# Squares of the mixing norms added on GpSimd, and their two ones matmuls moved back

**Profiler page.** How to read it: one execution, slowest core, us unless ns; L and a number is a source line. 1 busy time by engine, 2 the same in 40 slices (tenths; PEclk the granted TensorE clock), 3 DMA queues, 4 the chain that set the end, 5 groups by cost and what they waited for, 6 DMA issues and landing times.

```text
span 2439.6 us, 49189 instructions; the slowest of 8 cores (2436.7 to 2439.7 us)
## 1 busy us (share of the span) xinstructions
PE 2360.9 (97%) x15840; PEld 1531.0 (63%) x15840; DVE 1830.5 (75%) x3732; ACT 1251.4 (51%) x2301; POOL 191.4 (8%) x357
## 2 busy tenths in 40 slices
PE   2999999999999999999999999999999999999997
PEld 1566666666666666666665666666666566666664
DVE  4787869987787877986678755887667875598756
ACT  1334336883434354887533334588534334468844
POOL 0110000000011000010001001000000100100000
PEclk9999999999999999999999999999999999999998
DMA  9847975673638894575494536345316253644413
GB/s 246 148 81 145 210 155 79 137 158 79 104 53 141 173 200 78 95 139 118 92 181 96 100 70 103 60 77 85 69 24 108 41 99 74 109 71 78 79 19 71
DMA packets 79722, 258.67 MB, mean 106 GB/s; under 512 B 9072, under 2 KB 21360, under 8 KB 79472
## 3 DMA queue, kind: packets, MB, share of 16 engines
q0 software_dynamic: 45792, 166.22, 42.7%
q1 hardware_dynamic: 33680, 89.31, 12.5%
HBM read 409.05 MB, written 12.65 MB: 173 GB/s over the span
## 4 chain that ended last, share of the span: by engine, by line
PE 90%; DVE 3%; ACT 2%; issue 2%; DMA 1%; SPq 1%; DVEq 0%; ACTq 0%
PE PS L508 90%; DVE segs L1022 1%; DMA xT<-xs 1%; ACT segs L781 1%; SPq L1568 1%; ACT L781 1%; ACT lns L781 0%; DVE xT L1019 0%; DVE xT L1022 0%; DVE big L1019 0%; DVE lns L1022 0%; DVEq L293 0%; DVE big L1022 0%; DVE lns L1019 0%; ACT hT L781 0%
## 5 line engine op out<-in xcount | busy, mean ns | idle before, releaser
L508 PE MATMUL PS<-hT,wsl 128*128 128x362 bf16 (+9 forms) x9312 | 1453.5, 312 | 48.3 <-ACT hT L781 41.2
L508 PEld LDWEIGHTS PS<-hT,wsl 128*128 128x128 bf16 x9312 | 903.9, 98 | 521.1 <-issue 58.7
L508 PE MATMUL PS<-big,wsl 128*128 128x298 bf16 (+6 forms) x3264 | 520.3, 311 | 0.0
L508 PEld LDWEIGHTS PS<-big,wsl 128*128 128x128 bf16 x3264 | 319.0, 98 | 163.5
L1022 DVE SCALAR_TENSOR_TENSOR segs<-segs,vecs_s 128x362 f32<-128x362 f32 (+5 forms) x528 | 305.6, 579 | 37.2 <-ACT segs L781 2.1
L781 ACT ACTIVATE segs<-PS,vecs_s 128x364 f32<-128x364 f32 (+14 forms) x456 | 249.0, 546 | 153.2 <-PE PS L508 118.0
L1022 DVE SCALAR_TENSOR_TENSOR big<-PS,vecs_s,segs 128x362 bf16<-128x362 f32 (+13 forms) x444 | 252.8, 577 | 94.2 <-PE PS L508 81.9
L781 ACT ACTIVATE segs<-segs,vecs_s 128x298 f32<-128x298 f32 (+5 forms) x528 | 295.8, 582 | 44.7 <-DVE segs L1022 21.5
L781 ACT ACTIVATE segs<-PS,hb 128x362 f32<-128x362 f32 (+6 forms) x288 | 157.0, 552 | 304.7 <-PE PS L508 271.2
L1497 POOL DMA_DIRECT2D wsl<-wstream x266 | 143.8, 541 | 1745.6 <-PE PS L508 1650.6
L1022 DVE SCALAR_TENSOR_TENSOR segs<-segs,PS 128x362 f32<-128x362 f32 (+6 forms) x192 | 98.4, 516 | 145.4 <-PE PS L508 124.3
(11 more groups left out here) (98 smaller groups left out, 1624.1 us busy)
## 6 DMA issues: line engine op xcount, KB each, us to landing
wsl<-wstream POOLq DMA_DIRECT2D x266, 512.0 KB, 8.4
rows<-wada SPq DMA_DIRECT2D x83, 512.0 KB, 6.6
rows<-wstream POOLq DMA_DIRECT2D x46, 512.0 KB, 8.0
big<-wada SPq DMA_DIRECT2D x13, 512.0 KB, 13.6
rows<-xs SPq DMA_DIRECT2D x8, 576.0 KB, 4.8
folded<-wsl SPq DMA_DIRECT2D x8, 512.0 KB, 7.3
wsl<-folded SPq DMA_DIRECT2D x8, 512.0 KB, 3.6
xT<-xs SPq DMA_DIRECT2D x2, 1448.0 KB, 33.5
```

Source lines behind the costliest of these rows:

```text
L508: return p.e.matmul(out, lhsT, rhs, start=start, stop=stop)
```

**Old kernel.**

- time, median of 3 runs: 2443.18 us
- the profiled execution: 2442.4 us, span 2439.6 us
- TensorE matmul busy: 2360.9 us (97%)
- VectorE busy: 1830.5 us (75%), 3732 instructions
- ScalarE busy: 1251.4 us (51%)
- GpSimd busy: 191.4 us (8%), 357 instructions
- the chain that ended last: TensorE 90%, VectorE 3%, ScalarE 2%
- mean granted TensorE clock: 0.993 to 0.997 on the eight cores

**Computes.**

```python
merged = g_a * y_a + g_b * y_b + g_c * y_c
x = layer_norm(ALPHA * x + gt1 * (merged @ w_o[l]), ln1_g[l], ln1_b[l])
h = x * (1.0 + sc2) + sh2
up_a, up_g = jnp.split(h @ w_up[l] + b_up[l], 2, axis=-1)
f = jax.nn.gelu(causal_dwconv(up_a, conv_ffn[l]) + conv_ffn_b[l]) * up_g
x = layer_norm(ALPHA * x + gt2 * (f @ w_down[l]), ln2_g[l], ln2_b[l])
```

**Change tried.** The 12 mixing norms leave the list of norms whose squares VectorE adds, so GpSimd's chain `square_sums` adds them. Each mixing norm's two ones matmuls, before both after five groups, are now parted: the one for the sum after six groups, the one for the squares after eight.

```diff
-SQ_ON_VECTOR = tuple(range(24))
+SQ_ON_VECTOR = tuple(num for num in range(24) if num % 6 >= 3)
 ONES_MIX = 5
...
-            def norm_ones(num):
+            def norm_ones(num, which=(0, 1)):
                 lo, hi = norm_span(num)[4:]
-                ss, sq = norm_sums(num)
-                for q, src in enumerate((ss, sq)):
+                for q in which:
+                    src = norm_sums(num)[q]
                     b, was = take(("on", num, q), ("msq", num) if q == 0 else ("var", num))
                     p.wait_ge(*was)
                     p.wait_ge("rs" if q == 0 else squares_on(num), num, 7)
...
-                        norm_ones(it[0])
+                        norm_ones(it[0], it[2])
...
-                        ones_next.append([norm_number("m", l, run, s), ONES_MIX])
+                        ones_next.append([norm_number("m", l, run, s), ONES_MIX + 1, (0,)])
+                        ones_next.append([norm_number("m", l, run, s), ONES_MIX + 3, (1,)])
...
-                        ones_next.append([norm_number("f", l, run, s), ONES_FFN if s < 2 else ONES_END])
+                        ones_next.append([norm_number("f", l, run, s), ONES_FFN if s < 2 else ONES_END, (0, 1)])
```

**Estimate beforehand.** TensorE, busy 97% of the span, was taken to bound the kernel. Merge waits of -4 to +7 us, with 2.3 us of waits gone, gave -6 to +5 us; expected +1 us: 2444 us, range 2435 to 2456.

**After the run.** Change in run time: +2.1%.

The changed kernel is slower. Executions of 2481.91 and 2507.16 us stand against 2442 to 2443 us before: 1.0209 times as long, 95% interval 1.0176 to 1.0242, so that it lost time is clear and whether it lost over 2% is not. Two further executions (2600.1 and 2787.8 us) are left out because one die ran slow in them, and in the 2507.16 us one the cores of one die also had a lower granted clock (0.976 to 0.986) while those of the other took 2475 to 2478 us, so all that follows compares the 2481.91 us one. That is the profiled one, span 2479.3 us against 2439.7 us (1.6%).

What follows compares the result with a forecast made beforehand.

Steps and rivals of the forecast that it cites:

- The second ones matmul two groups ahead of the last gate: Mixing norms: Ln, Exp and table loads delay the last gate's tanh; TensorE's merge wait becomes 2.9 us, was 2.05 us.
- A VectorE with fewer adds queued gives the variance sooner: Mixing norms: variance about 1.3 us sooner cuts the merge wait to 1.6 us; over eight places -4 to +7 us.
- The 2.3 us wait ahead of the ones matmuls goes: TensorE's waits on adds before the ones matmuls, 2.3 us, vanish as sums get one and three more groups.
- 84 adds of about 0.5 us leave VectorE: Seven square adds leave VectorE in each of 12 norms, some 43 us busy time, almost none on the path.
- That interference as the strongest way to slower: GpSimd's and VectorE's two-input adds delay each other, about 1.2 us per norm in 12 norms: 2457 us; chance one in five.
- Weight loads stand well ahead of their use: On GpSimd's queue: weight loads share it with the adds, but stand well ahead of their use; no size given.
- seven adds of GpSimd end before the later ones matmul: Mixing norms: even at 1.0 us each, twice VectorE's, GpSimd's seven adds would end before the later ones matmul.

**Why the prediction was wrong.**

The forecast was 2444 us, within 2435 to 2456 us; the profiled execution took 2481.91 us. The main cause of the loss is the late place of the ones matmuls: with all squares on VectorE and only the two ones matmuls moved from five groups to six and eight, the kernel took 2471.8 us, 27.7 us more than the 2444.1 us of the kernel before, run beside it. GpSimd's adds alone, with the ones matmuls left in place, cost nothing that can be told (2446.3 us). Both together cost 38 us. The adds added 10 us at the late place and 2 us at the early one, and the wait for the sums is where it shows (9.4 us with the place alone, 16.0 us with both); that the reason is a VectorE already filled by the late norm is likely, but not shown apart.

Of the 39.6 us by which the span grew, 38.0 can be named: 8.4 us were waits for the merge, 13.7 us waits for the sums, 5.7 us other waits and 10.2 us TensorE's lower clock. The forecast's sum had -4 to +7 us for the first, -2.3 us for the second and nothing for the rest.

- *The second ones matmul two groups ahead of the last gate makes the merge wait 2.9 us in place of 2.05.* This mechanism was right. In the second norm the wait was 3.14 us, and over the kernel the merge waits went from 12.2 to 20.6 us, +8.4 where +7 was the upper end. Its terms were off both ways and nearly cancelled: in that norm it took 6.7 us for 7.0 from the ones matmul to the tanh, 2.5 us for 1.4 from there to the matmul, and TensorE filled 6.0 us of it for 5.5. With Ln and Exp put behind that gate's tanh (and squares on VectorE) the merge waits fell from 20.5 to 1.8 us and the place's cost from 27.7 us to about 13 us. Part of that is the clock, as TensorE was busy 2363.6 us there against 2368.0 us with the place alone.
- *A VectorE with fewer adds queued gives the variance sooner, down to 1.6 us of wait.* It didn't. The program's order puts mean and mean square behind the second ones matmul. In the first norm the first table load came 2.66 us after it (375.86 to 378.52), against 2.67 us before from the start of the pair, and in the second norm 2.93 us against 3.23 us; the merge waits grew.
- *The 2.3 us wait ahead of the ones matmuls goes.* This is the step that failed most: it became 16.0 us. The prediction gave the sums one more group to finish and did not ask what the late norm does to them; from the small waits before it concluded what could be won, and had no term for what could be lost. Six of the norm's eight wide operations (subtract and multiply) moved behind the merge add, the last to 394.43 us, between the residuals and the sums of the next stretch. With the place alone this wait was 9.4 us; with GpSimd's adds cut to one column and VectorE free of the squares it was gone.
- *84 adds of about 0.5 us leave VectorE, some 43 us.* They left (43.5 us), but VectorE's busy time went from 1830.5 to 1835.6 us. Its remaining adds of two SBUF operands were stretched from 519 to 672 ns in the mean, and the last one of the sum from 518 to 1084 ns. By the Trainium skill's page "SBUF — State Buffer", section "Who interferes with whom", a VectorE instruction with two SBUF inputs contends with a GpSimd instruction that reads SBUF, and not with one that only writes. The runs agree on both halves: idle adds on GpSimd brought the kernel before to 2508.8 us, and as many microseconds of idle memsets left it at 2445.3 us.
- *That interference as the strongest way to slower, at 2457 us and one chance in five.* The mechanism is real and was priced too low for the late place: there the full-width adds cost 26 us over one-column adds (2481.9 against 2455.9 us), their own length included. At the early place it is paid back by the squares that VectorE no longer adds: idle adds on GpSimd with the squares still on VectorE took 2508.8 us, the squares themselves on GpSimd 2446.3 us.
- *Weight loads stand well ahead of their use, and seven adds of GpSimd end before the later ones matmul.* Both held. Waits for weights were 3.7 us before and 5.4 us after, each a single one. In the second norm GpSimd's last add ended at 401.29 us, the ones matmul of the squares started at 403.97 us, and TensorE waited for GpSimd nowhere.
- *The clock.* The prediction had no term for it. TensorE was busy 10.2 us longer with the same matmuls. Behind waits of 3.14 and 2.00 us the granted clock was 0.72 in the 6 us from 428 us on, and behind a wait of 2.24 us it was 0.72 from 384 to 390 us.

**What to carry to other kernels.**

Putting a reduction's matmul later in a full instruction order moves everything that hangs on it: list what then stands ahead of the next stage's inputs on every engine, above all table loads in front of a small operation that the tensor engine needs. Before work goes from VectorE to GpSimd, look at what VectorE does at that moment: adds of two SBUF operands are held up by GpSimd's reads, so the relief is the moved time less the stretching. And price longer waits on TensorE above their length: here 27.8 us more of waiting came with 10.2 us more of busy time, as the clock fell behind waits of 2.0 and 2.24 us (right behind the longest, 3.14 us, it did not).

**What the runs showed of the hardware.**

GpSimd's f32 adds of squares (298 to 382 columns) took 1036 to 1060 ns in the mean, their delays by VectorE included, and one of a single column still took 362 ns. Undelayed, one of 346 columns took 0.92 us, against 0.51 us on VectorE. The Trainium skill's "GPSIMD Engine Reference" (section "Elementwise — side-by-side cycle accounting") puts the ratio at 1.96 for 2048 columns, and at 346 columns it is 1.8 here. The holding up goes both ways: three such adds of GpSimd took 4.51 us where VectorE added and multiplied beside them. Unexpected was the size of the interference. Work that no engine waits for, 91.6 us of GpSimd's time spread over 12 norms, made the whole kernel about 64 us longer. In those places VectorE has almost no idle time (it was busy 19.7 us of the 20 from 360 to 380 us), and an add of its that ran wholly beside one of GpSimd took 1.34 us in place of 0.54 (719 in place of 519 ns in the mean of the adds of squares).
